# Weaving the layer-0 key steps into the compression products of a hybrid attention step

## What was changed

The 16 key steps go into the list of `steps`. Key step n stands behind product 2n-1, its turn on VectorE behind product 2n-4, so that all stand in the first 32 products; the softmax pieces of the two halves stand behind products 13 to 18 and 29 to 34; all value steps stand behind products 32 to 60. The two side slots are gone and keys pass through the ring of three. The products of groups 0 to 7 use banks 5 and 6 alone, where before groups took turns between two pairs of banks; groups 8 to 15 still take turns. The turned pages get a buffer in `vc`, the new keys one of their own. Half of each key load from the third on is requested by GpSimd (before: from the sixth on), whose sums and requests now follow the list. The second set of compression weights is loaded in two column halves into `proj` behind groups 6 and 7; before, its first half went to `rows` earlier.

```diff
-        for cc in range(16):
-            plan.append((("k0", cc), k_s[0], cc + 1))
-            if cc == 4:
-                plan.append((("w1r", 0), None, 0))
-        for cc in range(2):
-            plan.insert(4 + cc, plan.pop(7 + cc))
-
-        EARLY_TURNS = {12: (0,), 13: (1, 2), 14: (3, 4), 15: (5,)}
-        V_AFTER = {4: 3, 8: 4, 11: 5, 15: 6, 18: 7, 27: 8, 30: 9, 34: 10, 38: 11, 42: 12, 46: 13, 50: 14, 54: 15}
+        V_AFTER = dict(zip((32, 33, 35, 37, 39, 40, 42, 44, 48, 50, 51, 53, 55, 57, 58, 60), range(16)))
+        K0_AFTER = {2 * n - 1: n for n in range(1, 16)}
+        TURN0_AFTER = {2 * n - 4: n for n in range(2, 16)}
+        SOFT_AFTER = {13: ("scores", 0), 14: ("blocks", 0), 16: ("sticks", 0), 17: ("exp", 0), 18: ("soft", 0),
+                      29: ("scores", 1), 30: ("blocks", 1), 31: ("sticks", 1), 33: ("exp", 1), 34: ("soft", 1)}
+        WEIGHTS_AFTER = {19: (0, 1), 20: (2, 3), 21: (4, 5), 45: (6, 7), 46: (8, 9), 47: (10, 11)}
...
-        for n in range(2):
-            value_steps(n)
+        steps.append(("turn0", 0))
         steps += [("turned", 0, g) for g in range(8)]
-        steps.append(("sums", 0))
-        value_steps(2)
+        steps.append(("k0", 0))
+        steps += [("sum", 0, 0), ("sum", 0, 1), ("turn0", 1), ("w1sum", 0), ("sum", 0, 2), ("sum", 0, 3)]
...
             steps.append(("product", i, 1))
-            if 20 <= i < 26:
-                steps.append(("weights", i - 20))
+            if i % 4 == 3 if i < 32 else i % 4 == 0 and i > 32:
+                steps.append(("combine", i // 4 if i < 32 else i // 4 - 1))
+            if i in TURN0_AFTER:
+                steps.append(("turn0", TURN0_AFTER[i]))
+            if i in K0_AFTER:
+                steps.append(("k0", K0_AFTER[i]))
+            if i in SOFT_AFTER:
+                steps.append(SOFT_AFTER[i])
+            if i in (31, 35):
+                steps.append(("w1sum", 1 + i // 35))
+            sa = a - 3 - (kp == 0)
+            if kp < 7 and 0 <= sa < 4:
+                steps.append(("sum", kp + 1, sa))
             if i in V_AFTER:
                 value_steps(V_AFTER[i])
...
-        sided = [e for e in ringed if e[0][0] == "k0" and e[0][1] % 5 < 2]
-        wide = [e for e in ringed if e[0][0] not in ("k1", "v1") and e not in sided]
+        wide = [e for e in ringed if e[0][0] not in ("k1", "v1")]
...
         def cmp_out(u, si, n):
-            return ps[2 * (u % 2) + si // 2][:, (si % 2) * 169:(si % 2) * 169 + n]
+            return ps[(5 if u < 8 else 2 * (u % 2)) + si // 2][:, (si % 2) * 169:(si % 2) * 169 + n]
...
-                    if si == 0 and u >= 2:
+                    if si == 0 and 1 <= u < 8:
+                        pe.wait_ge(c_y, u)
+                    if si == 0 and u == 8:
+                        pe.wait_ge(r_ps[0], 5)
+                        pe.wait_ge(r_sg, 5)
+                    if si == 0 and u >= 10:
                         pe.wait_ge(c_y, u - 1)
...
-            def load_value_block(t):
...
-            def load_second_half():
-
-                act.wait_ge(c_h, 28)
+            def load_w1_columns(hf):
+
+                act.wait_ge(c_h, 28 + 4 * hf)
                 for t in range(2):
-                    act.dma_start(proj[:, t, 0:8 * CH].rearrange("p (i n) -> p i n", n=CH)[:, :, 0:P],
-                                  w1_q[:, 1, 8 * t:8 * t + 8, P:2 * P]).then_inc(s_w2, 16)
+                    act.dma_start(proj[:, t, 0:8 * CH].rearrange("p (i n) -> p i n", n=CH)[:, :, hf * P:(hf + 1) * P],
+                                  w1_q[:, 1, 8 * t:8 * t + 8, hf * P:(hf + 1) * P]).then_inc((s_w1, s_w2)[hf], 16)
...
+            in_ring = [e[0] for e in wide]
+            asked = in_ring.index(("k0", 0)) + SLOTS
+            for n in range(asked - SLOTS, asked):
+                request_half(in_ring[n])
+            for step in steps:
+                if step[0] == "sum":
+                    sum_second(*step[1:])
+                elif step[0] == "k0" or step[0] == "turned" and step[2] == 7 or step[0] == "v":
+                    freed = {"k0": ("k0",), "turned": ("cmp",), "v": ("v0",)}[step[0]] + step[1:2 if step[0] != "v" else 3]
+                    while asked <= in_ring.index(freed) + SLOTS:
+                        request_half(in_ring[asked])
+                        asked += 1
```

More of the change, by code:

```diff
@@ L132, in w1v @@
         def w1v(s, o, hf):
[L134 to L138, removed]
+            return w1s(s, o)[:, hf * P:(hf + 1) * P]
         qT = sb("qT", KD * T)[:].rearrange("p (k t) -> p k t", t=T)
@@ L144, in trunk @@
         KT = big[:].rearrange("p (b i n) -> p b i n", b=2, i=8)
-        side = big[:].rearrange("p (s n) -> p s n", s=2)
         actT = big[:, 0:FT * T].rearrange("p (f t) -> p f t", t=T)
@@ L156, in trunk @@
         qb0 = pq[:, 0:2048].rearrange("p (b i c) -> p b i c", b=NB, i=8)
-        kn0 = pq[:, 2048:2304].rearrange("p (i n) -> p i n", i=8)
+        kn0 = sb("kn0", 256)[:].rearrange("p (i n) -> p i n", i=8)
         PT0 = qT.rearrange("p k t -> p (k t)").rearrange("p (y c n) -> p y c n", y=2, c=9)
@@ L160, in trunk @@
         PT1 = pq[:, 1024:2944].rearrange("p (j n) -> p j n", j=15)
-        KR = [x.rearrange("p (h o n) -> p h o n", h=NKV, o=8)
-              for x in (kT.rearrange("p k t -> p (k t)")[:, 0:2048], pq[:, 0:2048])]
         yc = pq[:, 2048:2048 + 507].rearrange("p (n r) -> p n r", r=3)
@@ L175, in trunk @@
         vc = vc_t[:].rearrange("p (b n) -> p b n", b=NB)
+        KR = [x.rearrange("p (h o n) -> p h o n", h=NKV, o=8)
+              for x in (kT.rearrange("p k t -> p (k t)")[:, 0:2048], vc_t[:, 0:2048], pq[:, 0:2048])]
         PTp0 = vc_t[:, 0:768].rearrange("p (b n) -> p b n", b=2)
@@ L215, in trunk @@
         s_half = [sem(f"s_half{i}") for i in range(SLOTS)]
-        s_slot += [sem("s_slot3"), sem("s_side0"), sem("s_side1")]
-        s_half += [sem("s_half3"), sem("s_side_half0"), sem("s_side_half1")]
+        s_slot.append(sem("s_slot3"))
+        s_half.append(sem("s_half3"))
         io_t, x_e, y_d, y_e = sem("x_and_y_turned"), sem("x_kept"), sem("y_kept_dve"), sem("y_kept_act")
@@ L329, in trunk @@
             steps.append(("product", i, 1))
-            if 20 <= i < 26:
-                steps.append(("weights", i - 20))
+            if i % 4 == 3 if i < 32 else i % 4 == 0 and i > 32:
[11 more added lines that the diff above has]
+                steps.append(("sum", kp + 1, sa))
             if i in V_AFTER:
                 value_steps(V_AFTER[i])
-            if i == 60:
-                steps.append(("back", 3))
+            for n in WEIGHTS_AFTER.get(i, ()):
+                steps.append(("weights", n // 6, n % 6))
+        steps += [("combine", 15), ("back", 3)]
         at = {s: n for n, s in enumerate(steps)}
         seconds_before = [sum(at[("second", k)] < at[("back", i)] for k in range(7)) for i in range(4)]
+        seconds_before_new = [sum(at[("second", k)] < at[("k0", 8 * g + 7)] for k in range(7)) for g in range(2)]
+        blocks_before = [sum(at[("blocks", g)] < at[("second", k)] for g in range(2)) for k in range(7)] + [2]
         backs_before = [sum(at[("back", i)] < at[("second", k)] for i in range(4)) for k in range(7)] + [0]
-        freed_at = []
         for step in steps:
             if step[0] == "v":
-                entry, when = (("v0", step[1], step[2]), v_c[0], 4 * step[1] + step[2] + 1), at[step]
+                plan.append((("v0", step[1], step[2]), v_c[0], 4 * step[1] + step[2] + 1))
             elif step[0] == "turned" and step[2] == 0:
[L344 to L348, removed]
+                plan.append((("cmp", step[1]), c_t, 8 * (step[1] + 1)))
+            elif step[0] == "turn0":
+                plan.append((("k0", step[1]), k_s[0], step[1] + 1))
+                if step[1] == 1:
+                    plan.append((("w1r", 0), None, 0))
         def ffn_plan(l):
@@ L380, in n_dmas @@
             if name[0] == "k0":
-                return 16 if name[1] < 5 else 8
+                return 16 if name[1] < 2 else 8
             return {"v0": 4, "gu": 2, "cmp": NPG, "k1": NPG // 2 + 1, "v1": NPG // 2 + 1}.get(name[0], 1)
-        sided = [e for e in ringed if e[0][0] == "k0" and e[0][1] % 5 < 2]
-        wide = [e for e in ringed if e[0][0] not in ("k1", "v1") and e not in sided]
+        wide = [e for e in ringed if e[0][0] not in ("k1", "v1")]
         slim = [e for e in ringed if e[0][0] in ("k1", "v1")]
         first_slim = [e[0] for e in wide].index(("out", 1, 0))
-        fill, fill_half = fill + [0] * 3, fill_half + [0] * 3
-        for i, e in enumerate(sided + wide[:first_slim] + slim + wide[first_slim:]):
+        fill, fill_half = fill + [0], fill_half + [0]
+        for i, e in enumerate(wide[:first_slim] + slim + wide[first_slim:]):
             if e in slim:
                 s = slim.index(e) % 4
-            elif e in sided:
-                s = 4 + sided.index(e) % 2
             else:
@@ L397, in trunk @@
             place[e[0]], landed[e[0]] = s, fill[s]
```

(142 more changed lines are left out.)

6 lines of the change are left out of this document (removed).

## What the kernel has to compute

```python
def stick_breaking_attention(q, k, v, q0):            # layer 0, heads 0-7
    ...
        z = jnp.einsum('bqhd,bkhd->bhqk', qc, k, preferred_element_type=jnp.float32) * scale
        past = (kpos[None, :] < qpos[:, None])[None, None]
        log_keep = jnp.where(past, jax.nn.log_sigmoid(-z), 0.0)
        log_gap = lax.cumsum(log_keep, axis=3, reverse=True) - log_keep
        w = jnp.where(past, jnp.exp(jax.nn.log_sigmoid(z) + log_gap), 0.0)
        return jnp.einsum('bhqk,bkhd->bqhd', w, vf).astype(qc.dtype)
...
def moba_attention(q, k, v, q0):                      # layer 0, heads 8-15
    ...
        gate = jnp.einsum('bqhd,bnhd->bqhn', qc.astype(jnp.float32), k_mean)
        _, idx = lax.top_k(gate, top)
        ...
        p = masked_softmax(jnp.concatenate([s_sel, s_own], axis=-1), jnp.concatenate([ok_sel, ok_own], axis=-1))
...
def compress_blocks(x, pe, w1, w2):                   # layer 1, cached keys and cached values
    ...
    flat = jnp.moveaxis(blocks, 3, 2).reshape(B, n_cmp, H, CMP_BLOCK * D)
    return jax.nn.silu(flat @ w1) @ w2
```

## The kernel as it stood

| what | value |
|---|---|
| median of three runs | 1347.4 us |
| the profiled execution | 1342.86 us |
| its span | 1341.2 us |
| mean granted TensorE clock | 0.949 |
| TensorE matmul busy | 1197.8 us (89%) |
| VectorE busy | 772.3 us (58%) |
| mean DMA rate | 176 GB/s of 236.19 MB |

### Profiler output for the unedited kernel

How to read it: one execution, slowest core, us unless ns; L and a number is a source line. 1 busy time by engine, 2 the same in 40 slices (tenths; PEclk the granted TensorE clock), 3 DMA queues, 4 the chain that set the end, 5 groups by cost and what they waited for, 6 DMA issues and landing times.

```text
span 1341.2 us, 27106 instructions
## 1 busy us (share of the span) xinstructions
PE 1197.8 (89%) x10492; PEld 955.6 (71%) x10492; DVE 772.3 (58%) x1580; ACT 245.7 (18%) x627; POOL 299.5 (22%) x447
## 2 busy tenths in 40 slices
PE   7997743569799999999999999998888799999998
PEld 4454532437678778799999965565445378999998
DVE  1914945959457451576775529467344218768744
ACT  2123501021011111100000011357534201000000
POOL 1104162425313330121211111053113021112100
PEclk9998965789989999999999999999999999999999
DMA  9837299988857680376645442452247554544451
GB/s 308 246 98 219 62 237 237 206 265 291 229 176 235 223 302 27 126 238 232 222 147 193 164 146 73 129 165 79 95 132 244 180 168 156 158 140 156 130 173 36
DMA packets 170275, 236.19 MB, mean 176 GB/s; under 512 B 13698, under 2 KB 137858, under 8 KB 169730
## 3 DMA queue, kind: packets, MB, share of 16 engines
q1 hardware_dynamic: 153890, 191.56, 45.8%
q0 software_dynamic: 12096, 40.80, 10.2%
q10 hardware_dynamic: 4160, 2.10, 0.6%
HBM read 229.09 MB, written 13.64 MB: 181 GB/s over the span
## 4 chain that ended last, share of the span: by engine, by line
PE 73%; DVE 7%; SPq 6%; DMA 5%; issue 5%; ACT 3%; POOL 0%; DVEq 0%; ACTq 0%
PE ps L855 20%; PE ps L646 12%; PE ps L883 11%; PE ps L821 5%; PE ps L932 5%; PE ps L606 4%; DMA ring<-in_cache_kv 4%; SPq L585 3%; SPq L456 2%; PE ps L833 2%; PE ps L1098 2%; PE ps L745 2%; PE ps L652 2%; ACT big L1238 2%; PE ps L797 1%
## 5 line engine op out<-in xcount | busy, mean ns | idle before, releaser
L646 PE MATMUL ps<-ring,xT 128*128 128x512 f32 (+1 forms) x384 | 158.6, 568 | 0.5 <-DMA ring<-in_w_in 0.5
L932 PEld LDWEIGHTS ps<-big,proj 128*128 128x128 f32 x896 | 129.9, 191 | 8.8 <-issue 7.5
L932 PE MATMUL ps<-big,proj 128*128 128x168 f32 (+1 forms) x896 | 135.5, 309 | 0.4 <-ACT qT L1238 0.4
L646 PEld LDWEIGHTS ps<-ring,xT 128*128 128x128 f32 x384 | 69.3, 190 | 78.0 <-issue 76.4
L855 PE MATMUL ps<-kT,proj 128*128 128x144 f32 x960 | 124.1, 286 | 0.0
L855 PEld LDWEIGHTS ps<-kT,proj 128*128 128x128 f32 x960 | 120.3, 190 | 0.0
L2229 POOL TENSOR_TENSOR big<-rows 128x576 f32<-128x576 f32 x22 | 51.0, 2317 | 257.5 <-DVE rows L1820 224.2
L855 PE MATMUL ps<-xT,ring 128*128 128x144 f32 x640 | 84.9, 286 | 0.0
L855 PEld LDWEIGHTS ps<-xT,ring 128*128 128x128 f32 x640 | 81.2, 190 | 0.2
L821 PE MATMUL ps<-xT,ring 128*128 128x288 f32 x256 | 65.4, 419 | 6.6 <-DMA ring<-in_w_out 6.6
L821 PEld LDWEIGHTS ps<-xT,ring 128*128 128x128 f32 x256 | 50.1, 197 | 20.9 <-issue 6.8
(11 more groups left out here) (319 smaller groups left out, 2194.1 us busy)
## 6 DMA issues: line engine op xcount, KB each, us to landing
ring<-in_w_gu SPq DMA_DIRECT2D x44, 1024.0 KB, 7.6
ring<-in_cache_kv SPq DMA_DIRECT2D x64, 512.0 KB, 6.5
ring<-in_cache_kv SPq DMA_DIRECT2D x224, 128.0 KB, 3.6
ring<-in_w_in SPq DMA_DIRECT2D x11, 2048.0 KB, 8.8
ring<-in_cache_kv POOLq DMA_DIRECT2D x176, 128.0 KB, 4.6
ring<-in_w_down SPq DMA_DIRECT2D x16, 1408.0 KB, 6.2
big<-in_cache_kv SPq DMA_DIRECT2D x72, 128.0 KB, 8.9
ring<-in_w_out SPq DMA_DIRECT2D x4, 2048.0 KB, 11.3
```

Of the source, the lines that this page charges most:

```text
L646: last = mm(ps[b + t][:, 0:w], xT[:, k, t * P:(t + 1) * P], src[:, k, :], start=k == 0, stop=k == KD - 1)
L932: last = mm(cmp_out(u, si, n), w, XS[(4 * kp + si) % XB][:, o, 0:n], start=o == 0, stop=o == 7)
```

## Measured

New time over old: 1.0353, so slower.

The woven kernel takes 1392.14 us (median of four runs, 1389.86 to 1394.01) where the kernel before takes 1344.7 us: a ratio of 1.0353, with a 95% interval of 1.0317 to 1.0389. It is 47 us slower; the forecast was 25 us faster.

What follows compares the result with a forecast made beforehand. Transfers limit the key stage and TensorE the later products; overlapping them gives a 283 us floor plus some 10% of stalls, 310 us in place of 335. That is 25 us less: 1322 us, between 1296 and 1348 us.

Steps and rivals of the forecast that it cites:

- the transfers idle for 60 us and TensorE for 80 us: Between about 158 and 510 us, 60 us of idle transfer time and some 80 us of idle TensorE time could be filled.
- a floor of 283 us with 10% of stalls: For the rewoven stretch, 283 us at least and some 10% of stalls: 310 us in place of 335.
- the single set of accumulator banks: First half of the products: each group waits for the combine of the one before; the key step between covers most.
- the loss of the two side slots: Before the key stage: only three loads are ahead, so less is fetched before it, about 8 us.
- 265 us of TensorE work: Products about 155 us, keys 32.5 + 23.0 us, values 36.6 us and small pieces: about 265 us.
- no work or bytes moved: Whole change: it removes no work from TensorE and no bytes.
- nothing behind the stretch changed: Behind the rewoven stretch: nothing changes.
- The strongest adverse way: First half of the products: late pages stall products, about 12 us for each of 20 loads, about 1370 us; slower 0.11.

## Afterwards

### Why the prediction was wrong

- **What it said:** the transfers idle for 60 us and TensorE for 80 us of a stretch of 335 us, so laying the key stage over the products ends it after a floor of 283 us with 10% of stalls, 25 us sooner: 1322 us. Measured: 1392.14 us, ratio 1.0353 (1.0317 to 1.0389). The rewoven stretch ends at 567.5 us and not at 520.5 us, 47.1 us later; the rest of the kernel is unchanged. Counted as the prediction counts, the stretch took about 382 us (335 + 47), so the stalls over its floor were, by this estimate, some 99 us and not 27.
- **The step that failed** is the one on the single set of accumulator banks: that each group of four products waits for the combine of the group before (the sums on VectorE that release the banks), and "the key step between covers most of that". The combine itself takes 1.4 us, and a key step of 2 us does cover that. What the step left out is what stands ahead of the combine in VectorE's list, which is the turn (the transposing) of the pages of a later key step, whose load is often still under way. The products waited 57.0 us for the combine, against 0.4 us of any waiting before.
- **The main cause, shown:** with only these turns moved behind the combines, same loads, same bytes, same TensorE list, the kernel took 1350.42 us (the repaired order). That is 42 of the 47 us. The wait for the combine went to 9.0 us, 20.0 us of waiting moved to the key steps, and the rest was gone. The trace of the woven kernel has VectorE idle for 16.5 us in front of a turn, until 201.82 us, and the 1.4 us combine behind that turn begins at 207.55 us; in the repaired order the same combine begins at 194.46 us. The Trainium skill says of VectorE that its queue is "one in-order queue" (DVE: scalar operands, raw-bit mode, write accounting and state across instructions, section "Flops that outlive an instruction"); the trace agrees, with the combine 13 us later where it stands behind the turn. A second set of banks for these products would free them from the combine too; that was not tried.
- **Why not even the repaired order wins:** at 1350.42 us it is still 0.6% slower than the kernel before (1.0031 to 1.0085). The prediction put the loss of the two side slots (two more 2 MB buffers for key pages) at about 8 us of earlier fetching. The kernel before, with only those slots taken away, took 1370.49 us, 25 us more: the term was mis-sized by three. At equal slots the repaired weaving wins 20 us (1370.49 to 1350.42), not quite what the slots cost. With half of the key bytes left out on top, the repaired order took 1323.06 us: the supply of pages still holds it.
- **The idle transfer time was hardly filled.** Between 158 and 400 us the DMA share was 0.96 and 0.77 before (over 128 and 114 us, 0.87 in the mean), 0.74 in the woven kernel, and 0.87 and 0.90 (over 122 and 120 us, 0.88 in the mean) in the repaired order, which is about where it had been before the change. From 400 us on it was 0.71 before (to 512 us) and 0.74 in the repaired order (to 525 us). The two rows from before the change (us, then busy us of TensorE, its weight loads, VectorE, ScalarE and GpSimd; granted clock, DMA share, GB/s):

```profile
158.00:286.00 128.00, 61.19 (x2317) 51.19 (x2314) 81.30 (x84) 9.39 (x17) 53.17 (x96) 0.66 0.96 228
286.00:400.00 114.00, 99.07 (x709) 75.51 (x690) 78.22 (x114) 19.30 (x45) 42.86 (x48) 0.90 0.77 236
```

- **The idle shares that misled:** idle shares of two engines were added as if any of it could be filled. (The prediction's own 265 us of TensorE work in 335 us leave 70 us idle, not the 80 us it names; this is small beside the miss.) Products, turns and loads were tied so that one waited for the next. The bytes were not the limit of the woven kernel: the repaired order moved the same bytes 42 us faster. With half of the key bytes left out of the woven kernel the DMA share fell from 0.74 to 0.43 (158 to 280 us) and 0.55 (280 to 400 us) and the time by the same 42 us, to 1350.19 us. Both point to the delay of each load, and not to the total of the transfers.
- **What held:** no work or bytes moved (TensorE 1197.8 and 1200.1 us busy, 236.2 MB both times), and nothing behind the stretch changed. The strongest adverse way, that in-order engines turn a late page into a stall of the products at some 12 us for each of 20 loads, has the right mechanism: the first 32 products and the 16 key steps ran from 160.7 to about 401 us, 240 us or 12 us for each of 20 loads. It stood at 1370 us, and slower times in all had a chance of 0.11. It cost 22 us more than that; a wait that it does not name is that of the values for pages, 35.5 us where the kernel before had 18.9 us, though no run shows this to be the whole difference.

### What to carry to other kernels

When a wait for a transfer is put into an engine's list, look at what stands behind it and who waits for that: short work that frees a buffer for a busy engine goes ahead of a wait for data that may be late. Idle shares of two stages can be laid over each other only as far as the ring looks ahead, so price the slots given up by taking them away alone from the kernel at hand. A long wait at the head of a stage may be worth nothing to shorten if another supply sets the pace behind it: here the first products began 13 us sooner when their sums went first, and the kernel took 1352.14 us against 1350.42 us.

### What the runs showed of the hardware

- TensorE pays a second time for being made to wait. The same 1024 product matmuls took 154.4 us before the change (135.5 + 18.9), 175.9 us in the woven kernel and 167.9 us with the order repaired; they waited 0.4, 75.2 and 30.7 us. The granted clock between 280 and 400 us was 0.80 in the woven kernel and 0.90 with the order repaired. After a wait of 13.3 us the next two products took 7.63 us at a granted clock of 0.63, that is partly at the 1.2 GHz level, and 4.87 us at 1.00, the 2.4 GHz level, where TensorE had worked on without a gap. The Trainium skill (TensorE: Matmul & The Clock Gate, section "Part 1: The HAM clock gate") says that the clock is set by how busy TensorE has been recently; these rows agree.
- The price falls on whatever comes first after the wait. The 16 key steps took 55.5 us before (32.5 + 23.0), where waits of 56.6 us in all (34.4 + 22.2) lay between them and the granted clock was 0.66 between 158 and 286 us, and 34.4 us in the woven kernel, where most of them followed a pair of products without a gap. So the weaving won 21.1 us on the key matmuls and lost 21.5 us on the products.
- SyncE's waits for a freed slot of the ring, in the woven kernel, were 77.4 us in 9 waits for key steps and 97.5 us in 7 waits (49.9 + 47.6) for turned compression pages, whose slot is held while products run between the pieces:

```profile
SPq L454 <- PE ps L746: 77.4, 9, 30.1
SPq L454 <- DVE vc L1900: 49.9, 4, 14.1
SPq L454 <- DVE pq L1900: 47.6, 3, 16.5
```

(us in total, times, longest). A wait ends when the slot is released and does not show for how long it was held. Whether turning those pages in one go would free the ring sooner was not tried.
